# Three PSUM banks for scores, three for turned tiles: another split in a decoder trunk's attention

## The chip, the cores and the metric

The kernel runs on one core of a Trainium2 chip. The metric is the device time of one execution in microseconds (us), the median of several runs. Less is better.

## The reference, cut to what matters

One inference step of two layers, over 512 prompt tokens and 8 x 8 sampled tokens. Each layer mixes a convolution group, an attention group of 8 heads with 2 key/value heads and three branches (compressed blocks, selected blocks, sliding window), and a pooling group; an output projection, a norm and a feed-forward part follow (dense in layer 0, experts in layer 1). The change lies in the attention alone:

```
s = einsum('bthgd,bnhd->bthgn', q, cmp[:, :, 0]) - slopes * dist      # compressed blocks
p = masked_softmax(s, ok);  o_cmp = einsum('bthgn,bnhd->bthgd', p, cmp[:, :, 1])
...
s = einsum('bthgd,bthkld->bthgkl', qb, g[..., 0, :]) - slopes * dist  # selected blocks
o_slc = einsum('bthgn,bthnd->bthgd', masked_softmax(s), values)
s = einsum('bthgd,bshd->bthgs', qb, wkv[:, :, 0]) - slopes * wd       # sliding window
o_swa = einsum('bthgs,bshd->bthgd', masked_softmax(s), wkv[:, :, 1])
o_att = gate[0] * o_cmp + gate[1] * o_slc + gate[2] * o_swa
```

With these sizes every block is selected and the window holds every earlier token, so that both branches are plain causal attention.

## The kernel before, in words

The program is written out by hand, one block of code for each engine, joined by semaphores; each engine runs its instructions in the order in which they stand. PSUM is one tensor `PS` of 8 banks with 512 columns. Outside attention the banks are used in pairs by projections. In attention (once in each layer) they are split: banks 0 to 3 take scores, entry e in bank e % 4; banks 4 and 5 take turned (transposed) tiles, tile n in bank 4 + n % 2; banks 6 and 7 take outputs. The copies of turned tiles go into `ptr`, with three places in SBUF.

Attention is cut into 24 units a layer, 0 to 23. A unit is a kind (`prompt` or `sample`), an index i, a group g of 4 heads and a branch w (0 selected, together with compressed; 1 window). The order of the units repeats 4 times, a_ = 0 to 3: prompt block 3 - a_, group 0, w = 0 and 1; sample pair a_, w = 0 and 1; the same prompt block, group 1, w = 0 and 1. So units 2, 3, 8, 9, 14, 15, 20 and 21 are samples. Prompt block i has (i + 1) * 128 keys: 512 columns at first, 128 at the end.

The four stages of a unit u run one iteration apart:

- PE in iteration u (L1714): waits for the weighed probabilities of unit v = u - 3 (`p_ready`), and turns v's tiles (`turn`, L1668; its matmuls are L1678 for compressed, L1680 for prompt, L1683 to L1686 for sample). Between them stand the scores of unit u (`scores`, L1636: L1643 and L1650 for prompt, L1657, L1662 and L1665 for sample) and, after the turning of the tile behind, the matmul of each copied tile with the values (`add_values`, L1690: L1698, L1700, L1705 to L1711). A sample unit has one tile, a prompt unit i + 1, and one more where w = 0.
- DVE in iteration u (L1251): `block_max(u)` (L1147 or L1154) and `head_max(u, j)` (L1166, or L1172 and L1175) add the bias to the scores, take the maximum and so free the bank (`s_read`). Between them stand `sums(u - 2)` (L1192 to L1207) and `weigh(u - 2, j)` (L1220, L1226), whose last sets `p_ready`. At the end of an odd iteration an output is copied (L1235, L1240), in iterations 2 to 9 there is a step on the residual (L1269, 0.76 us), and in 17 to 20 a weight split (L1186).
- ACT in iteration u (L843): the exponentials of unit u - 1 (L830 to L840) and the copies of unit u - 3's tiles (L806 through `turned`), which set `t_out`.

A prompt unit with w = 0 has five score entries, the compressed block's and one for each of four heads; with w = 1 it has four. Heads come in pairs, and `score_bank` is called for both before the first matmul:

```
banks = [score_bank() for _ in range(NKV)]
for kv, ps in enumerate(banks):
    M(ps[:, 0:(i + 1) * P], qp[rows, j, cols], kvz[rows, 2 - 2 * w, 0:(i + 1) * P], ...).then_inc(s_full, 1)
```

The order of PE's work on tiles, with its waits, comes from these lines:

```
turn(v, parts[0])
for at, part in enumerate(parts):
    ...
    if at + 1 < len(parts):
        turn(v, parts[at + 1])
    add_values(v, part, n, o)
```

`add_values` waits for the copy of its own tile (`t_out` n + 1); `turn` waits for a free bank. DMAs are issued by SP; the pages of sample pairs 2 and 3 wait for a sample tile's `add_values` (L416). Below are the functions that the change touches.

Of the kernel before, what the change touches and what calls it, by code (L numbers as in the profile page):

```python
# [25 lines left out]
NS = NB * TB  # L26
# [8 lines left out]
NBP, NBS = SEQ // LB, PAST // LB  # L35
NBLK = NBP + NB * NBS
# [76 lines left out]
def program(nc, a):  # L113
# [3 lines left out]
    with ctx:  # L117
# [48 lines left out]
        PS = ctx.enter_context(nc.psum_tensor("ps", [P, 8, 512], F32))  # L166
# [29 lines left out]
        ptr = PA[:, 4096:5632].rearrange("p (s n) -> p s n", s=3)  # L196
# [86 lines left out]
        def ev(name):  # L283
            return ctx.enter_context(nc.semaphore(name))
# [3 lines left out]
        def freed(name):  # L288
# [26 lines left out]
        s_full, s_read, p_max, p_exp, p_ready, t_full, t_out, av_done, o_out = (  # L315
            ev(n) for n in ("s_full", "s_read", "p_max", "p_exp", "p_ready", "t_full", "t_out", "av_done", "o_out"))
# [56 lines left out]
        def n_scores(u):  # L373
            kind, _, _, w = units[u]
            return (GRP if kind == "prompt" else 1) + (w == 0)
# [9 lines left out]
        def tiles_through(u):  # L385
            return sum(n_tiles(v) for v in range(u + 1))

        S_L = sum(n_scores(u) for u in range(U_L))
        T_L = tiles_through(U_L - 1)
# [236 lines left out]
        def _(act):  # L626
# [66 lines left out]
            for l in range(DEPTH):  # L693
# [106 lines left out]
                def turned(copies):  # L800
                    n = tt[0]
                    act.wait_ge(t_full, n + 1)
                    if n - l * T_L >= 3:
                        act.wait_ge(av_done, n - 2)
                    for i, (dst, src) in enumerate(copies(n)):
                        ins = nc.scalar.activation(dst, src, ACT.Copy)  # L806
                        if i == len(copies(n)) - 1:
                            done(ins, t_out)
                        else:
                            done(ins)  # L810
                    tt[0] += 1

                def copy_tile(u, part):
                    kind, i, g, w = units[u]
                    if kind == "sample":
                        turned(lambda n: [(ptr[:, n % 3, 0:256], PS[:, 4 + n % 2, 0:256]),
                                          (ptr[0:NS, n % 3, 256:384], PS[0:NS, 4 + n % 2, 256:384])] + (
                            [(ptr[0:NBLK, n % 3, 384:512], PS[0:NBLK, 4 + n % 2, 384:512])] if w == 0 else []))
                    elif w == 0 and part == 0:
                        turned(lambda n: [(ptr[0:NBP, n % 3, :], PS[0:NBP, 4 + n % 2, :])])  # L820
                    else:
                        turned(lambda n: [(ptr[:, n % 3, :], PS[:, 4 + n % 2, :])])

                def exp(u, j):
                    kind, i, g, w = units[u]
# [17 lines left out]
                for u in range(U_L + 3):  # L843
                    copies = n_tiles(u - 3) if u >= 3 else 0
                    heads = 0
                    if 1 <= u <= U_L:
                        act.wait_ge(p_max, l * U_L + u)
                        heads = GRP if units[u - 1][0] == "prompt" else 1
                    for j in range(max(copies, heads)):
                        if j < copies:  # L850
                            copy_tile(u - 3, j)
                        if j < heads:
                            exp(u - 1, j)

                    if 1 <= u < 1 + KD:
                        m = u - 1
                        done(nc.scalar.activation(h[:, m, :], in_parts[0][:, m, :].bitcast(F32), ACT.Identity, bias=par("bo", l, m), scale=ALPHA), h_scaled)
                    elif 16 <= u < 20:
                        split_high(l, pieces_start[l] + u - 16)
# [55 lines left out]
            with act.Fori(0, T) as t:  # L915
# [16 lines left out]
                for c in range(NEC):  # L932
                    w = 256 if c < NEC - 1 else P
# [37 lines left out]
        def _(dve):  # L971
# [61 lines left out]
            for l in range(DEPTH):  # L1033
# [95 lines left out]
                def score():  # L1129
                    e = entry[0]  # L1130
                    dve.wait_ge(s_full, e + 1)
                    entry[0] += 1
                    return PS[:, e % 4, :]

                mx, csum = SM[:, 44:48], SM[:, 84:88]

# [286 lines left out]
            with dve.Fori(0, T) as t:  # L1423
# [13 lines left out]
                for c in range(NEC):  # L1437
                    n = 256 if c < NEC - 1 else P
# [48 lines left out]
        def _(pe):  # L1487
# [60 lines left out]
            for l in range(DEPTH):  # L1548
# [78 lines left out]

                def score_bank():
                    e = entry[0]
                    if e - l * S_L >= 4:  # L1630
                        pe.wait_ge(s_read, e - 3)
                    entry[0] += 1
                    return PS[:, e % 4, :]

                def scores(u, e):  # L1636
# [31 lines left out]
                def turn(u, part):  # L1668
                    n, s, pc = tile[0], u % 4, pcmp[u // 2 % 2]
                    kind, i, g, w = units[u]  # L1670
                    if n - l * T_L >= 2:
                        pe.wait_ge(t_out, n - 1)
                    ps = PS[:, 4 + n % 2, :]
                    if kind == "prompt":
                        for j in range(GRP):
                            at = j % NKV * 2 * P + j // NKV * P
                            if part < 0:
                                last = nc.tensor.transpose(ps[0:NBP, at:at + P], pc[:, NBP * j:NBP * (j + 1)], ident)  # L1678
                            else:
                                last = nc.tensor.transpose(ps[:, at:at + P], pr[s][:, j, part * P:(part + 1) * P], ident)  # L1680
                    else:
                        if w == 0:
                            nc.tensor.transpose(ps[0:NBLK, 384:512], pc[:, 0:NBLK], ident)  # L1683
                        nc.tensor.transpose(ps[:, 0:P], pr[s][:, 0, 0:P], ident)
                        nc.tensor.transpose(ps[:, P:2 * P], pr[s][:, 0, P:2 * P], ident)
                        last = nc.tensor.transpose(ps[0:NS, 256:384], pr[s][:, 0, 2 * P:2 * P + NS], ident)  # L1686
                    last.then_inc(t_full, 1)
                    tile[0] += 1
# [25 lines left out]
                for u in range(U_L + 3):  # L1714
                    v = u - 3
                    scored, to_score = 0, n_steps(u) if u < U_L else 0
                    if v >= 0:
# [4 lines left out]
                        kind, i, _, w = units[v]  # L1722
                        parts = ([-1] if w == 0 else []) + list(range(i + 1)) if kind == "prompt" else [0]
                        turn(v, parts[0])
                        for at, part in enumerate(parts):
                            n = tile[0] - 1
# [301 lines left out]
```

## Time and profile before

| | |
|---|---|
| median of 3 runs | 1930.91 us (1930.87 to 1931.59) |
| the profiled execution | 1930.51 us |
| its span, first to last instruction | 1929.0 us |
| mean granted clock of TensorE | 0.929 |
| PE, DVE, ACT busy | 1740.8, 1338.6, 964.1 us |
| attention of layer 0 | 182 to 352 us |
| attention of layer 1 | 1022 to 1189 us |

### The profile page before, as it was taken

The numbers are of one execution on the slowest core, as the hardware profiler recorded it, in microseconds if no ns is written. First come the engines' busy times: TensorE is split into PE (matmuls) and PEld (weight loads), VectorE is DVE, ScalarE is ACT, GpSimd is POOL, SyncE is SP. The second block draws the span as 40 slices with busy tenths as digits, with TensorE's granted clock in tenths as the row PEclk, the third lists the DMA queues.
The fourth block names the chain that finished last, engine by engine and source line by source line (L and its number), as shares of the span: only waits on it lengthen the run. The fifth ranks groups of instructions, "written<-read, shape, count | busy, mean of one in ns | idle before, by whom it ended". The sixth has DMA issues, their size and how long they took to land.

```text
span 1929.0 us, 28267 instructions
## 1 busy us (share of the span) xinstructions
PE 1740.8 (90%) x10437; PEld 1485.0 (77%) x10437; DVE 1338.6 (69%) x2150; ACT 964.1 (50%) x1293; POOL 51.1 (3%) x74
## 2 busy tenths in 40 slices
PE   4998788979999999988998788969999999999991
PEld 4996445869999999978984456848888888888880
DVE  7795667464544454467975765468888888888886
ACT  4334565333121212123335663148887888888882
POOL 0000000000000000000000000020000000000002
PEclk8999787789999999998998976989999999999995
DMA  3740011112222222215420211158999999999984
GB/s 153 215 131 23 23 66 45 33 55 66 88 88 74 80 88 88 66 44 137 125 87 22 77 38 46 70 216 329 378 377 374 378 378 378 379 379 378 378 326 158
DMA packets 73300, 329.84 MB, mean 171 GB/s; under 512 B 16114, under 2 KB 29106, under 8 KB 55474
## 3 DMA queue, kind: packets, MB, share of 16 engines
q1 hardware_dynamic: 64530, 301.08, 42.1%
q0 software_dynamic: 6800, 23.38, 3.5%
q10 hardware_dynamic: 1872, 4.06, 0.5%
q8 instruction: 63, 1.03, 0.2%
q14 instruction: 35, 0.29, 0.1%
HBM read 309.70 MB, written 22.85 MB: 172 GB/s over the span
## 4 chain that ended last, share of the span: by engine, by line
PE 77%; DVE 15%; ACT 3%; issue 2%; DMA 2%; POOL 1%; DVEq 0%; ACTq 0%; POOLq 0%; SPq 0%
PE ps L1543 32%; PE ps L1842 18%; PE ps L1863 9%; DVE x L1066 3%; PE ps L1680 2%; PE ps L1579 2%; PE ps L1700 2%; PE ps L1512 2%; PE ps L1650 1%; PE ps L1566 1%; ACT parena L806 1%; PE ps L1662 1%; DVE parena L1020 1%; DVE w_middle L1013 1%; PE ps L1698 1%
## 5 line engine op out<-in xcount | busy, mean ns | idle before, releaser
L795 ACT ACTIVATE w_high<-w 128x1024 fp32r<-128x1024 f32 x82 | 87.0, 1061 | 266.7 <-PE ps L1543 265.4
L1842 PE MATMUL ps<-mixed_high,hidden_low 128*128 128x512 f32 x576 | 189.7, 400 | 2.8 <-DVE hidden_low L1418 2.5
L1842 PE MATMUL ps<-h_high,hidden_low 128*128 128x512 f32 (+1 forms) x576 | 161.2, 358 | 0.4 <-DVE w_high L1413 0.4
L1298 DVE TENSOR_TENSOR parena<-parena,ps 128x576 f32<-128x576 f32 x22 | 16.6, 754 | 184.5 <-PE ps L1543 181.4
L1543 PE MATMUL ps<-h_low,w_high 128*128 128x288 f32 x672 | 143.7, 295 | 0.0
L1543 PE MATMUL ps<-h_high,w_high 128*128 128x288 f32 x672 | 143.6, 295 | 0.0
L1543 PE MATMUL ps<-h_high,w_low 128*128 128x288 f32 x672 | 143.6, 295 | 0.0
L908 ACT ACTIVATE mixed_high<-w 128x2048 fp32r<-128x2048 f32 x74 | 139.1, 1912 | 6.1 <-DMA w<-in_moe_gu 3.6
L1543 PE MATMUL ps<-hidden_low,w_high 128*128 128x288 f32 x608 | 131.9, 298 | 0.0
L1842 PEld LDWEIGHTS ps<-mixed_high,hidden_low 128*128 128x128 f32 x576 | 109.2, 190 | 29.2 <-issue 2.6
L806 ACT ACTIVATE parena<-ps 128x512 f32<-128x512 f32 (+4 forms) x136 | 69.8, 514 | 123.3 <-PE ps L1680 42.6
L1066 DVE SCALAR_TENSOR_TENSOR x<-uext,par,x 128x512 f32<-128x512 f32 x240 | 124.5, 519 | 8.5
L908 ACT ACTIVATE h_high<-w 128x2048 fp32r<-128x2048 f32 (+1 forms) x72 | 113.4, 1623 | 28.6 <-DMA w<-in_moe_gu 28.1
L1842 PEld LDWEIGHTS ps<-h_high,hidden_low 128*128 128x128 f32 x576 | 102.6, 188 | 18.9 <-DVE w_high L1413 0.8
L1543 PE MATMUL ps<-in_high,w_low 128*128 128x288 f32 x576 | 113.5, 295 | 3.2 <-DVE w_low L1013 2.2
L1435 DVE TENSOR_TENSOR hidden_high<-carena,down_high 128x2048 fp32r<-128x2048 f32 x48 | 109.9, 2290 | 1.2
L1543 PEld LDWEIGHTS ps<-h_low,w_high 128*128 128x128 f32 x672 | 108.2, 189 | 0.0
L1543 PEld LDWEIGHTS ps<-h_high,w_low 128*128 128x128 f32 x672 | 108.2, 189 | 0.0
L1543 PEld LDWEIGHTS ps<-h_high,w_high 128*128 128x128 f32 x672 | 108.1, 189 | 0.0
L1186 DVE TENSOR_TENSOR w_low<-w,w_high 128x1024 fp32r<-128x1024 f32 x82 | 100.5, 1225 | 6.7 <-ACT w_high L795 4.3
L1543 PEld LDWEIGHTS ps<-hidden_low,w_high 128*128 128x128 f32 x608 | 99.2, 192 | 0.0
L1543 PE MATMUL ps<-in_low,w_low 128*128 128x288 f32 x448 | 94.9, 293 | 0.0
(356 smaller groups left out, 4030.8 us busy)
## 6 DMA issues: line engine op xcount, KB each, us to landing
w<-in_moe_gu SPq DMA_DIRECT2D x61, 2048.0 KB, 8.2
carena<-in_moe_dn SPq DMA_DIRECT2D x48, 1024.0 KB, 7.3
w<-in_split_w SPq DMA_DIRECT2D x82, 512.0 KB, 3.6
w<-in_w_in SPq DMA_DIRECT2D x32, 512.0 KB, 4.3
bias<-in_moe_dn SPq DMA_DIRECT2D x12, 1024.0 KB, 8.8
w<-in_moe_gu_last SPq DMA_DIRECT2D x12, 1024.0 KB, 7.7
parena<-sorted_rows POOLq DMA_DIRECT2D x12, 512.0 KB, 9.0
bias<-in_moe_dn SPq DMA_DIRECT2D x12, 512.0 KB, 10.5
```

What stands on the lines that cost most here:

```text
L795: done(nc.scalar.activation(piece_parts[p % 4][0], piece_raw[p % 4], ACT.Copy), w_high)
L806: ins = nc.scalar.activation(dst, src, ACT.Copy)
L908: nc.scalar.activation(up_high[c % 2][:, half], WR[k_ % 3][:, half], ACT.Copy).then_inc(up_high_ready, 1)
L1066: ins = V.scalar_tensor_tensor(out=out_, in0=src(k), scalar=par("cw", l, c * CW + k), in1=out_, op0=ALU.mult, op1=ALU.add)
L1186: done(V.tensor_tensor(lo, piece_raw[p % 4], hi.bitcast(F32), ALU.subtract), w_low)
L1435: V.tensor_tensor(low, raw, high.bitcast(F32), ALU.subtract).then_inc(dn_low_ready, 1)
L1512: last = M(PS[0:rows, b + n, 0:HALF], w, act_[:, cols], start=(i == 0), stop=(i == len(steps) - 1))
L1543: last = M(PS[0:rows, b + n, 0:HALF], w, act_[:, cols], start=(i == j == 0), stop=(i == len(steps) - 1 and j == 2))
L1579: last = M(PS[0:HD, b, 0:2 * (NBLK + 1)], cmpw[:, i, :], cmpt[:, c, :, :, i].rearrange("p b g -> p (b g)"), start=(i == 0), stop=(i == LB ...
L1680: last = nc.tensor.transpose(ps[:, at:at + P], pr[s][:, j, part * P:(part + 1) * P], ident)
L1842: last = M(PS[:, 2 + c % 2, 0:n], x_[:, k, :], w[:, k, :], start=(k == j == 0), stop=(k == KD - 1 and j == 2))
L1863: last = M(PS[:, 6 + n, :], h_, w[:, at:at + 512], start=(c == k == j == 0), stop=(c == NEC - 1 and k == last_k and j == 2))
```

## The change

Bank 3 goes from the scores to the turned tiles. Score entry e now lies in bank e % 3 and waits for the read of entry e - 3 (it was e - 4). Tile n lies in bank 3 + n % 3 and waits for the copy of tile n - 3 (it was n - 2). DVE's and ACT's reads follow.

```diff
@@ copy_tile (ACT) @@
-                        turned(lambda n: [(ptr[:, n % 3, 0:256], PS[:, 4 + n % 2, 0:256]),
+                        turned(lambda n: [(ptr[:, n % 3, 0:256], PS[:, 3 + n % 3, 0:256]),
...
-                        turned(lambda n: [(ptr[:, n % 3, :], PS[:, 4 + n % 2, :])])
+                        turned(lambda n: [(ptr[:, n % 3, :], PS[:, 3 + n % 3, :])])
@@ score (DVE) @@
-                    return PS[:, e % 4, :]
+                    return PS[:, e % 3, :]
@@ score_bank (PE) @@
                     e = entry[0]
-                    if e - l * S_L >= 4:
-                        pe.wait_ge(s_read, e - 3)
+                    if e - l * S_L >= 3:
+                        pe.wait_ge(s_read, e - 2)
                     entry[0] += 1
-                    return PS[:, e % 4, :]
+                    return PS[:, e % 3, :]
@@ turn (PE) @@
-                    if n - l * T_L >= 2:
-                        pe.wait_ge(t_out, n - 1)
-                    ps = PS[:, 4 + n % 2, :]
+                    if n - l * T_L >= 3:
+                        pe.wait_ge(t_out, n - 2)
+                    ps = PS[:, 3 + n % 3, :]
```

No instruction is added, removed or moved on any engine. The only difference in which semaphores are waited for is at the third tile of each layer, here in layer 0 on PE (a leading - is the kernel before, + the changed one; L1698 is `add_values`, L1680 `turn`):

```order
 L1698 MATMUL ps<-parena,vc 64x256 [waits t_out]
 L1698 MATMUL ps<-parena,vc 64x256
-L1680 MATMUL ps<-con,parena 128x128 [waits t_out]
-L1680 MATMUL ps<-con,parena 128x128 x3
+L1680 MATMUL ps<-con,parena 128x128 x4
 L1700 MATMUL ps<-parena,vtok 64x256 [waits t_out]
 L1700 MATMUL ps<-parena,vtok 64x256
```

The third tile finds a bank that attention has not used yet, and waits for nothing. Everywhere else the same semaphores are waited for, with other numbers.

## Rows read from the trace of the kernel before

**Rows 1.** The page, part 1: busy time, share of the span and instructions.
```profile
PE 1740.8 (90%) x10437; PEld 1485.0 (77%) x10437; DVE 1338.6 (69%) x2150; ACT 964.1 (50%) x1293; POOL 51.1 (3%) x74
```
**Rows 2.** Stretches: the attention of each layer; length, then each engine's busy us, PEclk.
```profile
182.00:352.00 170.00, 139.81 (x740) 82.83 (x740) 115.44 (x464) 97.32 (x242) 0.00 (x0) 0.77 0.14 44
1022.00:1189.00 167.00, 136.40 (x740) 81.27 (x740) 115.39 (x464) 97.27 (x241) 0.28 (x1) 0.79 0.14 45
```
**Rows 3.** Waits in 182 to 352 us: us in total, times, longest.
```profile
PE ps L1678 <- DVE parena L1220: 14.4, 4, 7.0
```
**Rows 4.** Line L1680, the whole span: its engine's idle time before it (us, times).
```profile
  ACT parena L806: 14.5, 21
```
**Rows 5.** Timeline, start of attention, units 0 and 1.
```profile
184.65 0.69 DVE L1166 CUSTOM_DVE_ANT_0 parena<-bias,ps 128x512 f32<-128x512 f32 x1
...
185.38 0.69 DVE L1166 CUSTOM_DVE_ANT_0 parena<-bias,ps 128x512 f32<-128x512 f32 x1
...
185.49 1.13 PE L1650 MATMUL ps<-kvz,qarena 64*128 64x512 f32 x4 [0.86 <-DVE sm L1166]
...
192.10 0.19 DVE L1205 TENSOR_REDUCE sm<-pc 128x4 f32<-128x32 f32 x1 [1.54 <-ACT parena L831]
```
**Rows 6.** Timeline, units 5 and 6.
```profile
216.23 1.99 PE L1650 MATMUL ps<-kvz,qarena 64*128 64x512 f32 x8
...
217.50 0.69 DVE L1166 CUSTOM_DVE_ANT_0 parena<-bias,ps 128x512 f32<-128x512 f32 x1 [0.57 <-PE ps L1650]
...
219.38 0.69 DVE L1166 CUSTOM_DVE_ANT_0 parena<-bias,ps 128x512 f32<-128x512 f32 x1
...
222.30 0.19 DVE L1147 TENSOR_TENSOR pc<-ps,con 128x32 f32<-128x32 f32 x1
```
**Rows 7.** Timeline, units 11 and 12, to PE's first tile of iteration 13.
```profile
262.15 1.56 PE L1650 MATMUL ps<-kvz,qarena 64*128 64x384 f32 x8
...
263.21 0.55 DVE L1166 CUSTOM_DVE_ANT_0 x<-bias,ps 128x384 f32<-128x384 f32 x1
...
265.97 0.52 PE L1643 MATMUL ps<-cblocks,qarena 128*128 128x16 f32 x4
...
266.68 0.19 DVE L1147 TENSOR_TENSOR pc<-ps,con 128x32 f32<-128x32 f32 x1
...
269.24 0.42 DVE L1166 CUSTOM_DVE_ANT_0 parena<-bias,ps 128x256 f32<-128x256 f32 x1
...
273.14 1.02 PE L1678 MATMUL ps<-con,pc 128*8 128x128 f32 x4 [3.96 <-DVE x L1220]
```
**Rows 8.** Timeline, unit 18, to PE's first tile of iteration 19.
```profile
305.88 1.97 PE L1709 MATMUL ps<-parena,carena 128*128 128x64 f32 x8
...
307.37 0.29 DVE L1166 CUSTOM_DVE_ANT_0 x<-bias,ps 128x128 f32<-128x128 f32 x1
...
310.47 1.01 PE L1678 MATMUL ps<-con,pc 128*8 128x128 f32 x4 [1.91 <-DVE parena L1220]
```
**Rows 9.** Timeline, units 22 and 23.
```profile
332.74 1.12 PE L1700 MATMUL ps<-parena,vtok 128*64 128x256 f32 x4
...
333.99 0.29 DVE L1166 CUSTOM_DVE_ANT_0 x<-bias,ps 128x128 f32<-128x128 f32 x1
...
334.76 0.40 PE L1683 MATMUL ps<-con,pc 128*40 128x128 f32 x1 [0.91 <-DVE parena L1226]
...
335.73 1.23 PE L1650 MATMUL ps<-kvz,qarena 64*128 64x128 f32 x8
...
336.67 0.29 DVE L1166 CUSTOM_DVE_ANT_0 x<-bias,ps 128x128 f32<-128x128 f32 x1 [0.19 <-PE ps L1650]
...
337.02 0.79 PE L1705 MATMUL ps<-parena,vc 40*128 40x128 f32 x2
```
**Rows 10.** Stretches: iteration 7's tiles in layer 0 and in layer 1; columns as in rows 2.
```profile
229.50:242.20 12.70, 12.49 (x49) 5.48 (x50) 6.84 (x21) 6.75 (x15) 0.00 (x0) 0.57 0.03 10
1069.30:1079.10 9.80, 9.40 (x49) 4.34 (x50) 6.39 (x20) 6.78 (x15) 0.00 (x0) 0.80 0.05 20
```

More of the change, by code:

```diff
@@ L815, in copy_tile @@
                     if kind == "sample":
-                        turned(lambda n: [(ptr[:, n % 3, 0:256], PS[:, 4 + n % 2, 0:256]),
-                                          (ptr[0:NS, n % 3, 256:384], PS[0:NS, 4 + n % 2, 256:384])] + (
-                            [(ptr[0:NBLK, n % 3, 384:512], PS[0:NBLK, 4 + n % 2, 384:512])] if w == 0 else []))
+                        turned(lambda n: [(ptr[:, n % 3, 0:256], PS[:, 3 + n % 3, 0:256]),
+                                          (ptr[0:NS, n % 3, 256:384], PS[0:NS, 3 + n % 3, 256:384])] + (
+                            [(ptr[0:NBLK, n % 3, 384:512], PS[0:NBLK, 3 + n % 3, 384:512])] if w == 0 else []))
                     elif w == 0 and part == 0:
-                        turned(lambda n: [(ptr[0:NBP, n % 3, :], PS[0:NBP, 4 + n % 2, :])])
+                        turned(lambda n: [(ptr[0:NBP, n % 3, :], PS[0:NBP, 3 + n % 3, :])])
                     else:
-                        turned(lambda n: [(ptr[:, n % 3, :], PS[:, 4 + n % 2, :])])
+                        turned(lambda n: [(ptr[:, n % 3, :], PS[:, 3 + n % 3, :])])
                 def exp(u, j):
```

## The prediction

> **What bounds the kernel now.** I read the page first: TensorE (PE) is busy 90% of the span, VectorE (DVE) 69%, ScalarE (ACT) 50% [rows 1]. Then the two stretches of attention, one per layer, since only they are changed: 170 and 167 us, in which PE is busy 82%, DVE 68% and ACT 57%, at a mean granted clock of 0.77 and 0.79 [rows 2]. No engine is full there. The engines hand over to each other, and the stretch is a chain of waits. The list of waits in the first stretch has as PE's longest 14.4 us in 4 cases for weighed probabilities from DVE [rows 3]: after each of them the chain runs through PE's tiles and back. Time lost in that chain is lost for the kernel, since the output projection starts only when attention's last outputs are read.
>
> **What the third tile bank gives: nothing.** Let T(n) be PE's turning of tile n and A(n) its matmul on the tile's copy. PE's order is T(n), A(n-1), T(n+1), A(n): ahead of T(n+1) stands A(n-1), which has waited until tile n-1 is copied. That is all that T(n+1) asks with two banks; with three it asks for tile n-2. PE does idle for copies, 14.5 us in 21 cases ahead of transposes over both layers [rows 4], but for the copies that A needs, or for work queued behind A, and no A asks for less now. Price 0, either way. The Trainium skill ("Perfetto Trace Analysis", section "Matmuls") says that independent matmul groups should rotate through different PSUM banks, so that the evacuation of one overlaps the matmuls of the next. By that rule the tiles would gain; it is rival 4, and the program's order speaks against it.
>
> **What the lost score bank costs.** A pair of scores (entries e and e+1 of a layer, counted from 0) is issued only when both its banks are free. With four banks that takes DVE's read of entry e-3, with three that of e-2. So I went through the 52 score steps of a layer in the timeline and compared PE's start with the end of the read that is now asked for. Most start more than 0.3 us behind it anyway. The others stand at the start, and in units 5, 6, 11, 12, 16 to 18, 22 and 23, which are those where PE has one sample tile beside the scores, or follow one. Two durations are needed. From the end of a read to PE's start: 184.65 + 0.69 = 185.34 to 185.49, so 0.15 us [rows 5]. From PE's start of a pair with 512 columns to DVE's read, where DVE waited for it: 216.23 to 217.50, so 1.27 us [rows 6]; for 128 columns at the lower clock 335.73 to 336.67, 0.94 us [rows 9].
>
> (a) Start. Entries 3 and 4 now wait for read 1, which ends 0.73 before read 2 does, at 184.61. They are full at 184.61 + 0.15 + 1.27 = 186.03, where DVE took the first at 185.38 [rows 5]: **0.65 us**. It goes through unit 0's maxima and ACT's exponentials into the sums, for which DVE waited 1.54 us until 192.10 [rows 5], and so to PE's first tile. The next two pairs slip by 1.0 and 1.7 us, but DVE's slack of 1.54 and ACT's queue take that.
>
> (b) Unit 5, second pair. It waits for read 17: 217.50 + 0.69 + 0.15 + 1.27 = 219.61 against 219.38 [rows 6]: **0.2 us**. PE's queue behind it (an A, a tile, unit 6's block entry) slips by 1.2 us. That is hidden: DVE comes to the block entry only at 222.30, after an output copy and a step on the residual (L1235, L1269) [rows 6]. Unit 6's second pair and the A behind it slip by nearly 3 us, into the time in which PE waits for the weighing of unit 4. If that cover were half a microsecond shorter, it would cost what (c) has.
>
> (c) Unit 11, the same with 384 columns. Read 38 ends 263.21 + 0.55 = 263.76, so the pair starts at 263.91. Two such pairs took 1.56 [rows 7], so one alone is about 0.9; it ends at 264.8, where it ended at 263.71. All behind it is 1.1 us later, the block entry at 267.05 in place of 265.97. DVE read that 0.71 after its start, at 266.68, and there is no step on the residual now that would hide it (u is over 9) [rows 7]. At most 1.08: **1.0 us**, on DVE, and so on the tile that PE starts at 273.14. In unit 12 the second pair waits for read 43, 269.24 + 0.42 + 1.0 + 0.15 = 270.8 [rows 7], takes about 1.1, and the A of the sample tile behind it takes 2.7 at the lower clock (305.88 to 308.56, the start of the idle time of 1.91 before 310.47) [rows 8]. It ends at 274.6, and the next tile would start at 274.1: **0.5 us** more.
>
> (d) Units 16 to 18. The three late pairs of units 16 and 17 cost DVE under 0.1 each, 0.2 in all. In unit 18 the second pair waits for read 64: 307.37 + 0.29 + 0.2 + 0.15 = 308.0, and 0.8 for the pair and 2.7 for A make 311.5, where the next tile started at 310.47 [rows 8]: **0.95 us** with the 0.2 inside it.
>
> (e) Units 22 and 23. Read 76 ends 333.99 + 0.29 = 334.28; the pair starts at 334.43 and runs about 0.8 (two took 1.23, the last of it shared), the A behind it 1.12, to 336.3, so the next tile goes from 334.76 to 336.25: 1.5. The next pair goes with it, from 335.73 to 337.23, is read until 337.23 + 0.94 + 0.29 = 338.46, and the last pair can start at 338.6 and end at 339.4; the A behind it goes from 337.02 to 339.35 [rows 9]: **2.3 us**. To the end of the stretch PE hardly waits, so it stays.
>
> One layer: 0.65 + 0.2 + 1.0 + 0.5 + 0.95 + 2.3 = 5.6. Layer 1 runs the same units in the same order, in a stretch of 167 us that DVE fills with the same 115.4 us [rows 2], so I count the sum twice. **Both layers: 11.2 us.** Nothing else moves. No instruction is added, ACT and DVE keep their order, and the loads that SP issues behind a sample tile's A (L416) go out some 3 us later and are needed tens of microseconds afterwards. The profiled execution took 1930.51 us, 1.5 over its span, and the median of the runs is 0.4 above it: 1930.91 + 11.2 = **1942.1 us**. About 0.2% (3.9 us) is what a measurement can tell from no change.
>
> **A price that no row shows** is what the new stalls do to PE's clock. Unit 7's tiles took 12.70 us at a mean granted clock of 0.57 in layer 0 and 9.80 us at 0.80 in layer 1 [rows 10]: the lower level (1.2 GHz) after the same gap cost 2.9 us more where it lasted longer. The stalls of 1.1 us come in units 5, 11 and 17 of two layers, 6 places; the bounds are 6 x 2.9 = 17.4 us up and as much down, since work is also moved into the gaps. I take 0, as the two layers differ by 0.02 in clock with nothing changed between them [rows 2], and put the bounds into the rivals. The Trainium skill ("TensorE: Matmul & The Clock Gate", section "A second HAM failure mode: psum-queue depth-cycling") tells of a kernel that loses the full clock by small idle times while it cycles through PSUM banks. By it the sum would lie nearer rival 1; the trace of before has no such case by itself.
>
> **The rivals.**
> 1. The stalls cost clock: in half of the six places it falls where it didn't, 3 x 2.9 = 8.7 us more, 1950.8. For it: these units are where PE was densest. Against: PE still works most of the time in each. Chance 0.20.
> 2. PE's lateness is mostly swallowed, since PE waits for the weighing anyway [rows 3], and only half of the sum is left: 5.6 us, 1936.5. Against: (c) and (e) sit where that slack is used up. Chance 0.15.
> 3. Faster. The A of the sample tile in units 6, 12 and 18 now runs 3 us later, inside the gap in which PE's clock is lost. If this shortens the time at the lower level by one step at all six such places, 17.4 is won and 11.2 lost: 1924.7. It decides from four places on. Against: over 2 us of idleness stay in each gap. Chance 0.03.
> 4. The third tile bank does pay: at best the 14.5 us of [rows 4] against 11.2, 1927.6. Against it stands PE's order. Chance 0.02.
>
> **How the numbers follow.** The forecast has 0.60. The range goes down past rival 2 and up past rival 1, 1935.5 to 1951.5, and leaves out rivals 3 and 4 and the upper part of rival 1. Slower by over 0.2%: the forecast, rival 1 and most of rival 2, 0.92. Within 0.2%: the low end of rival 2, and rival 4, 0.05. Faster: 0.03.
>
> **What would show it.** Right: at the start DVE waits for every second score; unit 12's block entry is read 1 us later, and unit 23's A is 2.3 us later, against the units before; each attention stretch is 5 to 6 us longer and no other stage is; ACT's and PE's waits for tiles are no shorter. Wrong: stretches as long as before, shorter waits for tiles, or a granted clock in attention more than 0.02 off 0.77 and 0.79.

## The result, and the profile after

The changed kernel takes 1940.83 us (median of 14 runs, 1933.60 to 1947.38), the kernel before, run beside it, 1929.65 (14 runs, 1928.18 to 1931.59). The ratio is 1.0058, with a 95% interval of 1.0049 to 1.0068: about 11.2 us slower. The forecast was 1942.1 with 11.2 us. The times of the changed kernel now scatter over 14 us, those of the kernel before over 3 (over 10 in the 22 runs that stand beside experiments 1 to 4); the profiled execution took 1936.39 us (span 1934.8), so it is one of the quick ones, and what follows from its rows explains 5.9 us, not 11.2.

Part 1 of the page, PE's row of work to be compared with [rows 1]:

```profile
PE 1747.5 (90%) x10437; PEld 1491.4 (77%) x10437; DVE 1338.8 (69%) x2150; ACT 963.8 (50%) x1293; POOL 51.1 (3%) x74
```

DVE and ACT do the same work in the same time. Stretches, columns as in [rows 2]: attention of layer 0, attention of layer 1, and what lies between them.

```profile
182.20:352.70 170.50, 137.74 (x740) 82.43 (x740) 115.26 (x463) 97.22 (x241) 0.00 (x0) 0.81 0.14 44
1023.20:1195.80 172.60, 141.91 (x740) 84.21 (x740) 115.19 (x463) 97.24 (x241) 0.01 (x1) 0.78 0.13 43
352.70:1023.20 670.50, 639.73 (x4604) 625.25 (x4604) 373.53 (x488) 182.14 (x233) 6.71 (x9) 0.97 0.26 81
```

From the first score to the end of the last output matmul, attention took 169.6 and 166.7 us before and takes 170.4 and 172.5 now: 0.8 and 5.8 more. The work between them took 670 before. The forecast had named a granted clock more than 0.02 off 0.77 and 0.79 as a sign of being wrong. Layer 1 has 0.78, but layer 0 has 0.81 for 0.77, so this sign is there: something else than the reckoned stalls had changed too.

Where PE idles for what. First line L1650 (score pairs) of the kernel before, then of the changed one; the numbers are PE's idle time before that line over the whole span, and how often.

```profile
  DVE sm L1166: 12.3, 20
```
```profile
  DVE sm L1166: 89.3, 54
```

PE's waits for DVE's read of an older score entry went from 12.3 to 89.3 us. This rise of 77 us is seven times what the kernel lost, since most of it takes the place of another wait: PE now stops ahead of the pair, where it used to stop ahead of the tile behind it. In the list of waits of layer 0 the row of [rows 3] went from 14.4 to

```profile
PE ps L1678 <- DVE parena L1220: 6.7, 3, 5.2
```

For the tile banks: L1680 of the changed kernel, idle for copies, against 14.5 us in 21 cases in [rows 4]; and ACT's idle time ahead of the copies (L806) for PE's L1680, the kernel before first.

```profile
  ACT parena L806: 12.2, 18
```
```profile
  PE ps L1680: 42.6, 37
```
```profile
  PE ps L1680: 42.2, 38
```

ACT waits as long as ever. PE's idle time ahead of L1680 is 2.3 us shorter, and the forecast had named shorter waits for tiles as a sign of being wrong. It isn't the third tile bank's work, though: with tiles back on two banks (experiment 1) PE waits there 13.7 us for copies, and the 1.5 us between the two kernels stand there as idle time without a releaser ("issue" is 15.2 us in the changed kernel and 13.7 in experiment 1), with every unit of layer 1 as long. The timeline of the changed kernel in layer 0, at the places of [rows 5 to 9]:

```profile
184.06 0.69 DVE L1166 CUSTOM_DVE_ANT_0 parena<-bias,ps 128x512 f32<-128x512 f32 x1 [0.23 <-PE ps L1650]
...
184.91 1.13 PE L1650 MATMUL ps<-kvz,qarena 64*128 64x512 f32 x4 [0.99 <-DVE sm L1166]
...
186.15 0.69 DVE L1166 CUSTOM_DVE_ANT_0 parena<-bias,ps 128x512 f32<-128x512 f32 x1 [0.66 <-PE ps L1650]
...
220.40 0.69 DVE L1166 CUSTOM_DVE_ANT_0 parena<-bias,ps 128x512 f32<-128x512 f32 x1 [0.23 <-PE ps L1650]
...
223.32 0.19 DVE L1147 TENSOR_TENSOR pc<-ps,con 128x32 f32<-128x32 f32 x1
...
265.60 0.19 DVE L1147 TENSOR_TENSOR pc<-ps,con 128x32 f32<-128x32 f32 x1 [0.67 <-PE ps L1643]
...
268.74 1.22 PE L1650 MATMUL ps<-kvz,qarena 64*128 64x256 f32 x4 [2.64 <-DVE sm L1166]
269.89 1.97 PE L1709 MATMUL ps<-parena,carena 128*128 128x64 f32 x8
...
271.66 0.42 DVE L1220 TENSOR_SCALAR x<-x,sm 128x384 f32<-128x384 f32 x1
...
272.51 0.80 PE L1678 MATMUL ps<-con,pc 128*8 128x128 f32 x3
...
307.64 0.80 PE L1650 MATMUL ps<-kvz,qarena 64*128 64x128 f32 x4 [3.07 <-DVE sm L1166]
...
310.99 1.01 PE L1678 MATMUL ps<-con,pc 128*8 128x128 f32 x4
...
332.98 0.29 DVE L1166 CUSTOM_DVE_ANT_0 x<-bias,ps 128x128 f32<-128x128 f32 x1
...
333.43 0.80 PE L1650 MATMUL ps<-kvz,qarena 64*128 64x128 f32 x4 [2.47 <-DVE sm L1166]
...
334.33 0.29 DVE L1166 CUSTOM_DVE_ANT_0 x<-bias,ps 128x128 f32<-128x128 f32 x1 [0.30 <-PE ps L1650]
...
335.21 0.40 PE L1683 MATMUL ps<-con,pc 128*40 128x128 f32 x1
...
337.56 0.80 PE L1650 MATMUL ps<-kvz,qarena 64*128 64x128 f32 x4 [0.58 <-DVE sm L1166]
338.12 0.63 PE L1705 MATMUL ps<-parena,vc 40*128 40x128 f32 x2
```

At the start DVE stands 0.66 us for the second pair, and 0.23 in unit 5; unit 5's lateness of PE is then hidden, for the block entry at 223.32 waits for nothing, as in [rows 6]. In unit 12 DVE waits 0.67 us for the block entry (265.60), which it did not in [rows 7]. Behind the pair at 268.74 stand a sample tile's matmuls (L1709) and only then the tile at 272.51, which DVE had weighed by 272.08. In unit 22 DVE waits 0.30 us for the late pair (334.33), which the forecast had not counted.

To see what each unit costs I took, for each of the 24 units, the end of DVE's last scalar on its maxima (L1170, or L1179 for samples), counted from attention's first score, in both kernels. How much later it comes in the changed kernel grows like this from unit to unit (us):

| step | forecast | layer 0 | layer 1 |
|---|---|---|---|
| unit 0 (a) | 0.65 | 0.62 | 0.62 |
| units 4 and 5 (b) | 0.2 | 0.25 | 0.29 |
| units 10 to 12 (c, DVE) | 1.0 | 0.93 | 0.93 |
| units 13 and 14 (c, queue) | 0.5 | 0.66 | 0.70 |
| units 15 to 20 (d) | 0.95 | 0.95 | 1.20 |
| unit 23 to the end (e) | 2.3 | 1.7 | 1.7 |
| sum of these | 5.6 | 5.1 | 5.4 |
| start, units 1 to 3 | 0 | 0 | +2.1 |
| units 7 and 8 | 0 | -2.9 | 0 |
| units 21 and 22 | 0 | -1.35 | -1.7 |
| attention | 5.6 | 0.8 | 5.8 |

(In layer 1, 0.62 of the start is the share that layer 0 shows; small steps elsewhere are left in the rounding.) The last three steps are of the clock's size and go with the granted clock; the last one also holds DVE's 0.30 us in unit 22, which belong to the bank. At units 7 and 8 it was layer 0 of the kernel before that was slow [rows 10]. Stretches of layer 1: units 21 and 22, the kernel before, then the changed one, with the granted clock third from the end.

```profile
1159.80:1165.10 5.30, 3.98 (x18) 3.13 (x20) 3.86 (x15) 1.98 (x6) 0.00 (x0) 0.70 0.34 94
1165.10:1172.90 7.80, 6.90 (x34) 4.09 (x32) 5.25 (x26) 1.53 (x4) 0.00 (x0) 0.50 0.02 7
```
```profile
1166.90:1171.30 4.40, 2.88 (x20) 2.09 (x20) 3.85 (x14) 2.23 (x6) 0.00 (x0) 1.00 0.15 26
1171.30:1178.30 7.00, 3.85 (x24) 2.24 (x24) 5.24 (x26) 1.29 (x4) 0.00 (x0) 0.87 0.15 61
```

Before, PE's clock fell in unit 21 (0.70) and was at 1.2 GHz through unit 22; now it is at 2.4 GHz through unit 21 and for most of unit 22 (0.87), and the two units take 11.4 us in place of 13.1. And the first 6.8 and the next 20 us of layer 1, before and after:

```profile
1021.90:1028.70 6.80, 5.60 (x26) 2.72 (x27) 5.46 (x18) 1.76 (x3) 0.00 (x0) 1.00 0.51 154
1028.70:1048.70 20.00, 12.90 (x62) 7.96 (x60) 10.80 (x41) 12.65 (x28) 0.00 (x0) 0.66 0.01 1
```
```profile
1023.20:1030.00 6.80, 4.88 (x16) 1.68 (x16) 3.69 (x13) 0.56 (x1) 0.00 (x0) 0.72 0.52 154
1030.00:1050.00 20.00, 15.61 (x54) 9.35 (x52) 12.59 (x45) 12.47 (x28) 0.00 (x0) 0.50 0.01 1
```

With pairs that wait for each other, PE falls to 1.2 GHz already within the first scores, and unit 3 comes 2.1 us later than in layer 0.

### The profile page after: what moved, and what is told of

It reads as the page before. It is cut to its first block, busy times and chain, and to the rows that moved or that the text cites. A ratio compares the mean times of both kernels' runs of the same rounds, so it can differ in the third digit from the quotient of the medians.

```text
span 1934.8 us, 28269 instructions
## 1 busy us (share of the span) xinstructions
PE 1747.5 (90%) x10437; PEld 1491.4 (77%) x10437; DVE 1338.8 (69%) x2150; ACT 963.8 (50%) x1293; POOL 51.1 (3%) x74
## 4 chain that ended last, share of the span: by engine, by line
PE 79%; DVE 14%; ACT 3%; issue 2%; DMA 1%; POOL 1%; DVEq 0%; ACTq 0%; POOLq 0%; SPq 0%
PE ps L1543 31%; PE ps L1842 19%; PE ps L1863 10%; DVE x L1066 3%; PE ps L1650 3%; PE ps L1680 2%; PE ps L1700 2%; PE ps L1579 2%; PE ps L1512 2%; PE ps L1566 1%; PE ps L1709 1%; DVE parena L1020 1%; PE ps L1662 1%; DVE w_middle L1013 1%; PE ps L1848 1%
## 5 line engine op out<-in xcount | busy, mean ns | idle before, releaser
L795 ACT ACTIVATE w_high<-w 128x1024 fp32r<-128x1024 f32 x82 | 87.0, 1061 | 266.8 <-PE ps L1543 265.6
L1298 DVE TENSOR_TENSOR parena<-parena,ps 128x576 f32<-128x576 f32 x22 | 16.6, 755 | 184.5 <-PE ps L1543 181.4
L908 ACT ACTIVATE mixed_high<-w 128x2048 fp32r<-128x2048 f32 x74 | 139.1, 1912 | 8.0 <-DMA w<-in_moe_gu 5.8
L806 ACT ACTIVATE parena<-ps 128x512 f32<-128x512 f32 (+4 forms) x136 | 69.8, 513 | 127.7 <-PE ps L1680 42.2
L908 ACT ACTIVATE h_high<-w 128x2048 fp32r<-128x2048 f32 (+1 forms) x72 | 113.4, 1624 | 24.0 <-DMA w<-in_moe_gu 23.4
L1650 PE MATMUL ps<-kvz,qarena 64*128 64x512 f32 (+3 forms) x256 | 62.7, 571 | 36.9 <-DVE sm L1166 36.8
```

What stands on the lines that cost most here:

```text
L795: done(nc.scalar.activation(piece_parts[p % 4][0], piece_raw[p % 4], ACT.Copy), w_high)
L908: nc.scalar.activation(up_high[c % 2][:, half], WR[k_ % 3][:, half], ACT.Copy).then_inc(up_high_ready, 1)
```

## The experiments

The edits are against the changed kernel or the kernel before, as said. Matmuls that are added write a bank that the next turned tile overwrites; nothing reads what they leave. Each ratio is against the kernel before, run beside.

**1. Tiles back on two banks, scores on three.** Bank 3 is used by nobody.

```diff
-                    if n - l * T_L >= 3:
-                        pe.wait_ge(t_out, n - 2)
-                    ps = PS[:, 3 + n % 3, :]
+                    if n - l * T_L >= 2:
+                        pe.wait_ge(t_out, n - 1)
+                    ps = PS[:, 4 + n % 2, :]
```

> The change's first half alone: three banks for scores, turned tiles back in two banks (4 and 5), bank 3 unused. My theory (the lost score bank is all of the cost, the third tile bank gives nothing): same as the changed kernel, 1.004 to 1.008 of the kernel before, ACT's and PE's waits for tiles unchanged. Rival (the third tile bank does pay, and hides part of a larger loss): 3 us or more slower than the changed kernel.

Measured: 1943.11 us (9 runs, 1935.30 to 1947.97), 1.0061 [1.0043, 1.0079]. Its attention of layer 1, in the row of the stretch:

```profile
1025.50:1198.10 172.60, 141.90 (x740) 84.20 (x740) 115.20 (x463) 97.21 (x241) 0.00 (x0) 0.78 0.14 43
```

This is the changed kernel's row to 0.03 us in every engine, and each of its 24 units ends within 0.02 us of the other's. In layer 0 the start took 2.1 us more than in the changed kernel, and from unit 3 on nothing differs by more than 0.02. The third tile bank is worth nothing, and the whole loss comes from the score bank. The Trainium skill ("Perfetto Trace Analysis", section "Matmuls") has independent matmul groups rotate through different PSUM banks. For the scores the trace agrees (a bank fewer costs 11.2 us), for the tiles it does not: an order in which PE waits for the last tile's copy ahead of the next tile leaves a third bank nothing to do.

**2. Three banks, each waited for just ahead of its own matmul.** In the changed kernel both banks of a pair are waited for before the first matmul.

```diff
-                            banks = [score_bank() for _ in range(NKV)]
-                            for kv, ps in enumerate(banks):
+                            for kv in range(NKV):
+                                ps = score_bank()
```

> The changed kernel, but each of a pair's two banks is waited for just ahead of its own matmul, so that the first head's scores need only entry e-3 read. My theory: the lag that DVE itself sees goes (0.65 at the start and 0.2 in unit 5, in each layer, 1.7 us in all), but PE still stands at the second matmul until entry e-2 is read, so the queue behind it stays late: about 9.5 of 11.2 us stay, 1.004 to 1.006. Rival (DVE's wait for the first of a pair is the cost): most of it goes, within 3 us of the kernel before.

Measured: 1931.52 us (10 runs, 1930.82 to 1935.96), 1.0013 [1.0000, 1.0026]. Nine to ten of the eleven microseconds are back (1.4 by the medians, 2.5 by the ratio are left), where my theory kept 9.5 of them: it failed, and the rival held. PE's wait for reads (L1650), and DVE's first reads of the second pair in unit 0:

```profile
  DVE sm L1166: 51.1, 46
```
```profile
185.65 0.69 DVE L1166 CUSTOM_DVE_ANT_0 parena<-bias,ps 128x512 f32<-128x512 f32 x1
...
186.38 0.69 DVE L1166 CUSTOM_DVE_ANT_0 parena<-bias,ps 128x512 f32<-128x512 f32 x1
```

DVE reads without a break (0.73 us apart) where it stood 0.66 before, and unit 0 ends where it ends with four banks, 4.9 us after the first score. From the units' ends: the steps at units 0, 5 and 11 are gone, 0.47 is left at unit 12, 0.59 at unit 19 and 1.1 to 1.3 at unit 23, some 2.2 us a layer. These are places where a sample tile's matmuls stand behind the second bank's wait, as before. So what the bank cost was first of all that a pair asked for two banks at once. By the units some 6 us of the gain are the waits (10.5 us of steps before, some 4.4 now). The rest goes with the clock, though no step shows it by itself: the medians of the mean granted clock over a kernel's runs are 0.934 here, 0.927 for the changed kernel and 0.930 before.

**3. The sample tile's matmuls moved ahead of the late pair.** In the changed kernel, where v is a sample, `add_values` goes ahead of the last score step.

```diff
                             until = -(-to_score * (at + 1) // len(parts))
+                            if kind == "sample":
+                                until = max(0, to_score - 1)
```

> The changed kernel, but where PE has one sample tile beside the scores, its value matmuls (add_values) are issued ahead of the unit's last score step instead of behind it. It fills PE's wait for the bank with work that is ready. My theory (units 11, 12, 18, 22, 23: the work queued behind the late pair is the cost, 1.0 + 0.5 + 0.75 + most of 2.3 us a layer): about 8 of 11.2 us go, 1.001 to 1.003 of the kernel before. Rival (DVE's lag): unchanged from the changed kernel, 1.005 to 1.007.

Measured: 1945.19 us (5 runs, 1942.90 to 1950.72), 1.0082 [1.0056, 1.0108]: worse, where it should have helped. The timeline of unit 5:

```profile
220.55 0.49 PE L1705 MATMUL ps<-parena,vc 40*128 40x128 f32 x2 [0.16 <-ACT parena L806]
220.96 1.10 PE L1709 MATMUL ps<-parena,carena 128*128 128x64 f32 x8
...
222.32 1.02 PE L1650 MATMUL ps<-kvz,qarena 64*128 64x512 f32 x3
...
223.49 0.69 DVE L1166 CUSTOM_DVE_ANT_0 parena<-bias,ps 128x512 f32<-128x512 f32 x1 [1.11 <-PE ps L1650]
```

The A takes 1.8 us (220.55 to 222.3) and the stall that it should fill 1.0; DVE now waits 1.11 for the pair in place of 0.23. Unit 23 took 7.1 us in both layers, against 4.1 in the changed kernel. Filling a stall pays only where the filler is shorter than it and what is pushed back isn't what the next engine waits for.

**4. Three tile banks that are used: PE turns two tiles ahead.**

```diff
-                            if at + 1 < len(parts):
-                                turn(v, parts[at + 1])
+                            while turns < len(parts) and turns <= at + 2:
+                                turn(v, parts[turns])
+                                turns += 1
```

> The changed kernel, but PE turns tiles two ahead of the value matmuls instead of one, which is what a third tile bank allows. My theory: the third bank pays only with such an order; PE's waits for copies (14.5 us ahead of turns, some 20 ahead of value matmuls, both layers) shrink by a half at most and a part of that is on the path: 3 to 8 us faster than the changed kernel, 1.002 to 1.005 of the kernel before. Rival (the tile pipeline is bound by ACT's copies, 0.6 us each with exponentials between): no change from the changed kernel.

Measured: 1939.66 us (7 runs, 1937.99 to 1944.88), 1.0050 [1.0033, 1.0066]. PE's idle time for copies ahead of L1680 falls from 12.2 to 9.4 us, and ahead of L1700 it is 12.5 us in 28 cases against 23.4 in 54 before. But the waits for weighed probabilities ahead of L1680 rise from 4.9 to 14.2 us: a good part of the idleness has only moved. What is left is 1.2 us of time where my theory had 3 to 8, and the intervals don't tell it from none: unit 19 and unit 13 come 0.5 and 0.9 us later than in the changed kernel, as the turned tiles delay scores. Even with an order that uses it, the bank has no measured worth.

**5. The kernel before, with the later wait placed behind the pair.** Four banks, but PE also waits for the read of the entry two back before it goes on: the delay of the queue behind the pair without that of the pair itself.

```diff
                                   start=True, stop=True).then_inc(s_full, 1)
+                            if entry[0] - l * S_L >= 4:
+                                pe.wait_ge(s_read, entry[0] - 3)
```

> The kernel before with its four and two banks; only PE waits for the read of entry e-2 behind each pair of scores (e, e+1), where the changed kernel waits for it ahead of the pair. DVE gets its scores as early as before; what stands behind the pair in PE's queue is late, by 0.8 to 1.1 us less than in the changed kernel. My theory (a late queue costs by itself): units 11, 12, 18, 22 and 23 cost about 0.2 + 0.4 + 0.2 + 0.8 us a layer, 3 us in all, 1.001 to 1.003, and nothing at the start or in unit 5. Rival (only DVE's lag costs, which the run with split waits took away): as the kernel before within 1 us.

Measured: 1930.33 us (10 runs, 1927.14 to 1932.41), 0.9998 [0.9988, 1.0008]. The late queue alone does nothing that the median shows, where I had expected some 3 us: my theory failed here. In the trace only unit 23 is later by it, by 0.63 us in each layer, where I had put 0.8. The costs of units 12 to 19 need the pair itself to be late too.

**6, 7. Unread matmuls in the gaps, to hold the clock.** They stand before the wait for the weighed probabilities, so many that the gap is partly filled, in the kernel before (6) and in the changed one (7), with the same counts.

```diff
+                    for _ in range({3: 13, 7: 8, 9: 1, 13: 7, 15: 1, 19: 3, 21: 3}.get(u, 0)):
+                        M(PS[:, 4 + tile[0] % 2, 0:256], ident, CON_[:, 0:256], start=True, stop=True)
                     if v >= 0:
                         pe.wait_ge(p_ready, l * U_L + v + 1)
```

> The kernel before, with matmuls that nobody reads (256 columns, into the bank of the next turned tile, which is free) in PE's idle time ahead of its waits for weighed probabilities: 13, 8, 1, 7, 1, 3 and 3 of them in iterations 3, 7, 9, 13, 15, 19 and 21. Expected if PE's busy time keeps the clock: granted clock in attention over 0.9 where it was 0.77 and 0.79, and 8 to 20 us less in all. Rival (the gaps are too short or the added work is in the way): within 3 us of the kernel before, or slower.

> The changed kernel with the same added matmuls. If both kernels now run attention at the full clock, their difference is the price of the bank alone, without the clock. From the trace of the changed kernel I count 4.6 us a layer at equal clocks: 9 us slower than the run with the added matmuls in the kernel before, with a spread of runs as narrow as the kernel before has. Rival (the clock is most of the loss): under 5 us.

Measured: 6: 1904.63 us (4 runs, 1902.40 to 1908.10), 0.9864 [0.9847, 0.9880]. 7: 1947.27 us (4 runs, 1945.03 to 1949.19), 1.0088 [1.0071, 1.0106]. Stretches of 6:

```profile
182.20:340.20 158.00, 144.96 (x812) 91.37 (x812) 115.19 (x463) 97.26 (x242) 0.00 (x0) 0.87 0.15 48
1012.90:1166.20 153.30, 138.22 (x812) 86.32 (x812) 115.16 (x463) 97.23 (x241) 0.00 (x0) 0.92 0.15 49
```

Seventy-two added matmuls take 26 us off the kernel before: attention is 12 and 13 us shorter at a clock of 0.87 and 0.92. The gain is above the 8 to 20 us expected, and layer 0's clock is below the 0.9. Run 7 tells why the same counts don't fit three banks:

```profile
226.87 0.92 PE L1650 MATMUL ps<-kvz,qarena 64*128 64x384 f32 x4 [2.97 <-DVE sm L1166]
...
229.91 6.24 PE L1718 MATMUL ps<-con 128*128 128x256 f32 x16
235.99 0.60 PE L1678 MATMUL ps<-con,pc 128*8 128x128 f32 x4
```

The gap lies ahead of the pair now (2.97 us), the eight added matmuls come behind it at a clock of 0.50 to 234 us (0.58 over the row), take 6.24 us, and the tile starts only at 235.99. So 7 answers nothing about what three banks cost at the full clock.

**8. The kernel before with the waits of experiment 2.**

> The kernel before with each bank of a pair waited for just ahead of its own matmul. With four banks the first head then needs entry e-4 and the second e-3. My theory: with four banks hardly any pair is late for DVE, so within 1 us of the kernel before apart from the clock, 0.998 to 1.001. Rival (PE gains by issuing the first matmul early): 2 us or more faster.

Measured: 1930.36 us (10 runs, 1928.74 to 1933.65), 1.0001 [0.9992, 1.0011]. PE's idle time for reads ahead of L1650 falls from 12.3 us in 20 cases to 6.9 in 16, and no time comes of it. The edit helps three banks only, so it restores something and adds nothing.

**9. The changed kernel with unread matmuls where its own gaps lie.**

```diff
+                    for _ in range({(0, 2): 1, (1, 0): 1, (1, 1): 1, (5, 1): 1, (6, 2): 5, (11, 1): 1, (12, 2): 5,
+                                    (16, 2): 2, (17, 1): 1, (18, 2): 5, (22, 2): 4}.get((u, e), 0)):
+                        M(PS[:, 3 + tile[0] % 3, 0:256], ident, CON_[:, 0:256], start=True, stop=True)
                     if kind == "prompt":
...
+                    for _ in range({3: 10, 7: 2, 9: 1, 13: 1, 15: 1, 19: 1, 21: 3}.get(u, 0)):
```

> The changed kernel again with unread matmuls, placed for its own idle times: 1 to 5 of them ahead of the late score pairs (units 0, 1, 5, 6, 11, 12, 16, 17, 18, 22), and 10, 2, 1, 1, 1, 1, 3 ahead of the waits for weighed probabilities in iterations 3, 7, 9, 13, 15, 19, 21. In the first try 8 and 7 of them stood where the changed kernel still had a late pair and its values to do, so they were in the way. My theory: with the clock kept up, what is left against the kernel before with its own added matmuls (1904.6 us) is the bank's price without the clock, 4.6 us a layer by the trace: 1912 to 1917 us, granted clock over 0.95. Rival (the clock is most of the loss): under 1909 us. Rival (the stalls themselves are more than the trace shows): over 1920 us.

Measured: 1902.31 us (4 runs, 1899.32 to 1903.80), 0.9856 [0.9836, 0.9876]: not the 1912 to 1917 of my theory, but below the 1909 of the rival that the clock is most of the loss. Stretches, then the end of unit 18's maxima in layer 1 of this kernel:

```profile
182.50:336.20 153.70, 139.92 (x832) 85.89 (x832) 115.21 (x463) 97.25 (x241) 0.00 (x0) 0.97 0.15 49
1008.30:1162.00 153.70, 139.94 (x832) 85.90 (x832) 115.15 (x463) 97.25 (x241) 0.00 (x0) 0.97 0.15 49
...
1008.35 0.62 PE L1646 MATMUL ps<-cblocks,qarena 128*128 128x16 f32 x4 [0.89 <-ACT yt L785]
...
1125.77 0.17 DVE L1170 TENSOR_SCALAR sm<-sm 128x4 f32<-128x4 f32 x1
```

and of experiment 6:

```profile
1012.92 0.62 PE L1643 MATMUL ps<-cblocks,qarena 128*128 128x16 f32 x4 [0.89 <-ACT yt L785]
...
1128.53 0.17 DVE L1170 TENSOR_SCALAR sm<-sm 128x4 f32<-128x4 f32 x1
```

Unit 18 comes 117.42 us after the first score with three banks (1125.77 - 1008.35) and 115.61 with four. At the full clock the bank costs 1.8 us to that point and 1.9 to unit 23 in a layer, not 5.1 to 5.4. By steps: 0.62 at the start, 0.17 at unit 5, 0.78 at units 11 and 12, 0.18 at 16 and 17, and within 0.08 of zero at units 13, 19 and 23 (in experiment 6 unit 23 itself had fallen to 1.2 GHz). The two kernels' added matmuls don't stand in the same places, so this compares two fillings, not the bank alone. So I had been wrong to take the price of the bank as one number: the part that DVE waits for is 1.9 us a layer at either clock, and the work queued behind late pairs costs the other 3.2 to 3.5 only while PE runs at 1.2 GHz. At 2.4 GHz it is done before DVE has weighed the next tile. That 9 is no slower than 6 (the intervals overlap) fits with its clock, 0.97 against 0.87 and 0.92, which makes up for the bank.

**10 to 12. Is there a best version?** 10 is 6 with the split waits. 11 puts more unread matmuls into four banks (also in iterations 19, 21 and 23, and ahead of one pair in units 6 and 18). 12 is 9 with the split waits.

> The kernel before with four score banks, the added matmuls in its idle times, and each bank of a pair waited for alone: the two edits that did not hurt, together. Expected: as the kernel before with added matmuls, 1901 to 1906 us, since with four banks the split waits gave nothing measurable. Rival: the two get in each other's way, over 1908 us.

> Four score banks and two tile banks, with the added matmuls at 6, 4 and 3 ahead of iterations 19, 21 and 23 and one ahead of the last pairs of units 6 and 18, so that the late units keep the full clock too. At the full clock the traces put the lost bank at 1.9 us a layer. Theory: 3.8 us faster than the changed kernel with its added matmuls (1902.3 us), 1897 to 1900. Rival (added matmuls now in the way): over 1903.

> The changed kernel with its added matmuls and each bank of a pair waited for alone. Theory: the 1.9 us a layer at the full clock are DVE's wait for the first head of a pair, which waits for both banks only because the code asks for both first; so they go, unit by unit as with four banks: 1897 to 1901 us. Rival (the second head is late as well, so that a part stays): 1900 to 1902.

Measured: 10: 1903.46 us (4 runs, 1902.53 to 1910.83), 0.9878 [0.9851, 0.9906]. 11: 1903.76 (4 runs, 1903.39 to 1905.38), 0.9870 [0.9854, 0.9887]. 12: 1901.32 (4 runs, 1899.07 to 1904.96), 0.9854 [0.9838, 0.9871]. Five versions lie within 4 us and their intervals overlap. In 11 the clock still fell once in unit 19 of layer 0 (8.1 us for that unit, against 4.95 where it held), so its expected 1897 to 1900 was not reached (over 1903 was its rival). 10 came out as expected. In 12, at the full clock, unit 12 of layer 1 keeps 0.5 us and unit 18 comes after

```profile
1006.21 0.62 PE L1646 MATMUL ps<-cblocks,qarena 128*128 128x16 f32 x4 [0.89 <-ACT yt L785]
...
1122.56 0.17 DVE L1170 TENSOR_SCALAR sm<-sm 128x4 f32<-128x4 f32 x1
```

116.35 us: 0.7 behind four banks, where 9 was 1.8 behind. The other 0.2 are at the start, where an added matmul stands ahead of the second pair. So the second head's wait keeps a part, as the rival to 12 said. All five beat both kernels, the one before by 1.2 to 1.5%.

## Why the prediction held, and where it didn't

**The third tile bank: nothing.** Shown by experiment 1, to 0.02 us in every unit of layer 1. PE's shorter wait for copies, one of the signs against the forecast, comes to no time there. Experiment 4 adds that an order which uses the bank shortens PE's waits for copies, and saves 1.2 us of time, if any.

**(a) and (b)** held: 0.62 for 0.65, and 0.25 to 0.29 for 0.2. The chain that was reckoned (read's end, 0.15 us, PE's start, 1.27 us, DVE's read) is in the rows: the read at 184.06 ends at 184.75, the pair starts at 184.91, and DVE reads it at 186.15, 1.24 later. The cover named for unit 5 (an output copy and a residual step) was there.

**(c)** held, 0.9 for 1.0 on DVE and 0.7 for 0.5 in the queue. **(d)** held, 0.95 and 1.2 for 0.95; its own terms (308.0 + 0.8 + 2.7 against 310.47) come to 1.0. The forecast took both parts for one price, though; experiment 9 shows that the queue's part exists at 1.2 GHz alone. That these costs stay wherever PE's queue is late is what the theories of experiments 2 and 5 rested on, and both failed. My A of 2.7 us in (c) and (d) was read from a stretch at the lower clock, so the number was right for this kernel, and would have been wrong for one whose clock holds.

**(e)** came out at 1.7 for 2.3 from the end of unit 22 on, but part of it lies inside unit 22. Counted from DVE's first read of a head there (333.99 before, 332.98 now), the tile of unit 23 came 1.46 us later where I had 1.5 (334.76 and 335.21), and the A behind the last pair 2.1 later where I had 2.3 (337.02 and 338.12); the end of attention came 1.95 later. The step that I had left out is DVE's own wait of 0.30 for the late pair (334.33). The two durations that I took were right, 0.80 for the pair and 1.12 for the A, at a granted clock of 0.50 as before. What was too large is the last term: A starts 0.56 us behind its pair's start, and I had it wait for the pair's full 0.8. Experiment 5 bears on it: the late queue by itself costs 0.63 there.

**The clock, taken as 0.** In the profiled executions it is not zero; it is a sum of terms of both signs. Rival 1's mechanism shows, but at a place that I had not counted: at the start, 2.1 us a time. It is there in 5 of the 8 attention stretches of profiled kernels with three banks, paired waits and nothing added to hold the clock (the changed kernel, experiments 1, 3 and 4), and in none of the 8 of the kernel before and experiments 2, 5 and 8. At units 5, 11 and 17, where I put it, no stretch shows it. For rival 3's mechanism the evidence is weaker. Units 21 and 22 take 11.41 us in all six stretches of the changed kernel and experiments 1 and 4, against 12.7 to 13.1 before and in 5. But experiment 3, which has three banks and paired waits too, took 12.8 and 12.7, split waits on three banks (2) took 11.15 and 12.84, and on four (8) 12.1 and 11.15. Units 7 and 8 take 16.3 in the same six stretches (16.6 in 4), where layer 0 of the kernel before and both layers of 5 took 19.3 to 19.5; but layer 1 of the kernel before took 16.4, and both layers of 8, with four banks, 16.3. So the 2.9 us that layer 0 won there can be chance, and are not shown to come from the bank. Rival 3 priced this at up to 2.9 at each of six places, around units 6, 12 and 18; what was won came behind the first of them and at one that I had not named, and not at the others. (The tiles that the forecast calls unit 7's are those turned in iteration 7, unit 4's.)

**The total.** The steps measure 5.1 + 5.4 = 10.5 us for the 11.2 reckoned, and 11.1 with DVE's 0.30 of unit 22 in each layer. In the profiled execution attention took 6.6 us more, for by the table the clock gave back 4.3 in layer 0 and cost 0.4 in layer 1; outside attention 0.7 was won, which leaves 5.9. The median execution lost 11.2. If its steps are those of the trace, the clock's terms about cancel there, +0.7 by difference or less. Only one execution of each kernel has a trace, so where the clock stood in the others isn't shown. Their mean clock is: over the changed kernel's runs it goes from 0.931 (1933.6 us) to 0.924 and 0.925 (1946.1 and 1947.4), some 1.8 us for each 0.001, and that covers most of the spread. That the forecast fell within 2 us of the median owes something to that cancelling: the sum of the waits was reckoned well, and a term of several us that was taken as 0 happened to come to little. Rivals 2 and 4 are out: the sum was not swallowed, and the tiles gained nothing.

## What to carry to other kernels

Before a buffer is moved from one use to another, find for each user the wait that stands ahead of its acquisition in program order; if that wait already implies the old one, the buffer is worth nothing there. Acquire buffers one at a time, each just before its use: with the pair's waits split, three score banks were within 0.13% of four, where waiting for both at once cost 0.58%. And look for gaps that cost TensorE its clock before looking for banks: 36 unread matmuls a layer were worth 26 us, more than twice what the bank cost.

## What the runs showed of the hardware

- Small matmuls in the gaps hold the granted clock. With 46 a layer it rose from the changed kernel's 0.81 and 0.78 to 0.97 in both attentions, and the kernel took 1902.3 us. They must lie where PE really idles: eight of the same kind, behind a late pair, ran at a mean of 0.58, and that kernel was slower than the changed one without them (ratios of 1.0088 and 1.0058 to the kernel before).
- The Trainium skill ("TensorE: Matmul & The Clock Gate", section "A second HAM failure mode: psum-queue depth-cycling") tells of small idle times between matmul groups, while a kernel cycles through PSUM banks, that make the clock swing. The trace agrees in part: the stall between pairs at the start took the clock down to 0.72 in the first 6.8 us of layer 1, but not in layer 0 of the same execution (1.00). The stalls of units 5 and 11 in layer 0 are about as long (0.98 and 0.85 us, against 0.98 and 0.92 at layer 1's start) and did not: the clock was 1.00 from 214.7 to 222.2 us and from 260.0 to 265.6.
- The same program with the same inputs varied by 14 us over 14 executions, with the time following the mean granted clock (0.931 at 1933.6 us, 0.924 at 1946.1). The kernel before varied by 3 in the 14 beside it and by 10 in 22 others.
- From the end of DVE's read to PE's start 0.15 to 0.16 us passed at every one of the changed kernel's 24 late pairs.
